# Filter weight parts on other engines, gating slots woven elsewhere, and a split wait in a hybrid encoder layer

## The edit

Three things. In the head, the products and copies that make the weight parts move from GpSimd and VectorE to VectorE and ScalarE, in another order; the hidden result is split in three pieces instead of two, one hidden output goes into the steps, and the loads of `deltaRow` and the table are issued after the second tile of x. In the second result, gating slots 64 to 67 run between the five early gate tiles, and the rest of the slots four places earlier. In the first loop, TensorE's first k transform waits for 17 units, and the 18th unit and `st_e` are waited for behind it.

```diff
@@ -331,14 +331,15 @@
             sp.dma_start(out=fw2, in_=fw2_d).then_inc(small_ld, 16)
             sp.dma_start(out=w3[0:64, :], in_=fw3_d).then_inc(w3_ld, 16)
             sp.dma_start(out=w3[64:128, :], in_=fw3_d).then_inc(w3_ld, 16)
-            sp.dma_start(out=deltaRow, in_=rowp_d[:, R_DELTA:R_DELTA + 512].partition_broadcast(128)
-                         ).then_inc(filt_ld, 16)
-            sp.dma_start(out=tabj[:, 0:896], in_=tabS_d.rearrange("p a b -> p (a b)")).then_inc(filt_ld, 16)
             for i in range(NT):
                 wait_past(sp, xt_ld[i % 8], 16 * (i // 8))
                 if i == 14:
                     sp.wait_ge(f_wp, 2)
                 sp.dma_start(out=xt[i], in_=x[i * 128:(i + 1) * 128, :]).then_inc(xt_ld[i % 8], 16)
+                if i == 1:
+                    sp.dma_start(out=deltaRow, in_=rowp_d[:, R_DELTA:R_DELTA + 512].partition_broadcast(128)
+                                 ).then_inc(filt_ld, 16)
+                    sp.dma_start(out=tabj[:, 0:896], in_=tabS_d.rearrange("p a b -> p (a b)")).then_inc(filt_ld, 16)
                 if i == 3:
                     sp.dma_start(out=gpmRow, in_=rowp_d[:, R_GPM:R_GPM + 1024].partition_broadcast(128)
                                  ).then_inc(norm_ld, 16)
@@ -477,12 +478,6 @@
             pl.wait_ge(small_ld, 80)
             for o in range(2):
                 pl.memset(fsum[o], 0.0).then_inc(f_ss, 1)
-            pl.wait_ge(w3_ld, 32)
-            pl.wait_ge(f_wa, 1)
-            pl.tensor_tensor(out=w3, in0=w3, in1=WH, op=ALU.subtract).then_inc(f_wp, 1)
-            pl.wait_ge(f_wm, 1)
-            pl.tensor_tensor(out=WL[0:64, :], in0=w3[0:64, :], in1=WM[0:64, :], op=ALU.subtract).then_inc(f_wp, 1)
-
             for w in range(32):
                 pl.wait_ge(f_sq, w + 1)
                 for d in range(2):
@@ -581,8 +576,8 @@
             def filter_products(w):
                 s, o = w // 2, w % 2
                 cols = slice(s * 128, s * 128 + 128)
-                if w % 16 == 0:
-                    pe.wait_ge(f_hs, 4 * (w // 16) + 4)
+                if w in (0, 8, 16):
+                    pe.wait_ge(f_hs, w // 2 + 4)
                     pe.wait_ge(f_sin, 17 + w // 16)
                 for d in range(2):
                     wc = slice(o * 1024 + d * 512, o * 1024 + d * 512 + 512)
@@ -752,15 +747,18 @@
 
             def first_loop_and_third_projection():
                 pe.wait_ge(tab_ld, 48)
-                pe.wait_ge(hy_ob, 18)
-                pe.wait_ge(st_e, 16)
+                pe.wait_ge(hy_ob, 17)
                 for g in range(34):
                     if g < 32:
                         loop_k(0, g)
                     if g >= 2:
                         loop_inverse(0, g - 2)
+                    if g == 0:
+                        pe.wait_ge(st_e, 16)
                     if g < 32:
                         loop_z(0, g)
+                    if g == 0:
+                        pe.wait_ge(hy_ob, 18)
                     if g < 24:
                         hy_late(g)
                     if g >= GATE_G:
@@ -868,10 +866,16 @@
                 for e in range(5):
                     early_gate(e, 0)
                     early_gate(e, 1)
+                    if e == 1:
+                        gate_slot(64)
+                        gate_slot(65)
+                    elif e == 3:
+                        gate_slot(66)
+                        gate_slot(67)
                 for n2 in range(18):
                     if n2 < 16:
                         inverse_step_two(16 + n2)
-                    gate_slot(64 + n2)
+                    gate_slot(68 + n2)
                     if 1 <= n2 < 7:
                         early_gate(5 + (n2 - 1) // 2, (n2 - 1) % 2)
                     if n2 == 2:
@@ -1018,6 +1022,14 @@
                 eight = stats[:, S_SS1 + 8 * b:S_SS1 + 8 * b + 8]
                 act(eight, eight, AF.Sqrt, 1.0 / D, epsT[:, 0:1]).then_inc(n_sd, 1)
 
+            def filter_weights(part):
+                if part == 0:
+                    ac.wait_ge(f_wa, 1)
+                    ac.copy(out=WL[64:128, :], in_=WH[64:128, :]).then_inc(f_wa, 1)
+                else:
+                    ac.wait_ge(f_wp, 1)
+                    ac.copy(out=WM, in_=w3).then_inc(f_wm, 1)
+
             def hidden_high(g):
                 c = slice(1024 * g, 1024 * g + 1024)
                 ac.wait_ge(f_q, 2 * g + 4)
@@ -1025,9 +1037,12 @@
 
             def hidden_layers():
                 act(nrc[:, 0:1], epsT[:, 0:1], AF.Sin)
-                for layer in range(2):
-                    for ch in range(2):
-                        hidden_layer(layer, ch)
+                hidden_layer(0, 0)
+                hidden_layer(0, 1)
+                filter_weights(0)
+                hidden_layer(1, 0)
+                filter_weights(1)
+                hidden_layer(1, 1)
                 hidden_high(0)
 
             def filter_exp(s):
@@ -1084,7 +1099,7 @@
                         filter_evict(w - ALAG - 1)
                     if w < 32 and w % 2 == 0:
                         filter_exp(w // 2)
-                    if w == 1:
+                    if w == 3:
                         hidden_high(1)
                     if 1 <= w < 33:
                         filter_square(w - 1)
@@ -1330,42 +1351,42 @@
                     ve.tensor_copy(out=WH, in_=w3).then_inc(f_wa, 1)
                 elif part == 1:
                     ve.wait_ge(f_wa, 1)
-                    ve.tensor_copy(out=WL[64:128, :], in_=WH[64:128, :]).then_inc(f_wa, 1)
+                    tt(w3, w3, WH, ALU.subtract).then_inc(f_wp, 1)
                 else:
-                    ve.wait_ge(f_wp, 1)
-                    ve.tensor_copy(out=WM, in_=w3).then_inc(f_wm, 1)
-
-            def hidden_split(g, part):
-
-                c = slice(1024 * g, 1024 * g + 1024)
+                    ve.wait_ge(f_wm, 1)
+                    tt(WL[0:64, :], w3[0:64, :], WM[0:64, :], ALU.subtract).then_inc(f_wp, 1)
+
+            def hidden_split(t, part):
+
+                c = (slice(0, 512), slice(512, 1024), slice(1024, 2048))[t]
+                r2 = rH[64:128, 0:c.stop - c.start]
                 if part == 0:
-                    ve.wait_ge(f_q, 2 * g + 4)
+                    ve.wait_ge(f_q, 4 if t < 2 else 6)
                     ve.tensor_copy(out=HL[0:64, c], in_=h2T[:, c]).then_inc(f_hs, 1)
                 elif part == 1:
-                    ve.wait_ge(f_hs, 4 * g + 1)
-                    tt(rH[64:128, :], h2T[:, c], HL[0:64, c], ALU.subtract).then_inc(f_hs, 1)
+                    ve.wait_ge(f_hs, 4 * t + 1)
+                    tt(r2, h2T[:, c], HL[0:64, c], ALU.subtract).then_inc(f_hs, 1)
                 elif part == 2:
-                    ve.wait_ge(f_hs, 4 * g + 2)
-                    ve.tensor_copy(out=HM[64:128, c], in_=rH[64:128, :]).then_inc(f_hs, 1)
+                    ve.wait_ge(f_hs, 4 * t + 2)
+                    ve.tensor_copy(out=HM[64:128, c], in_=r2).then_inc(f_hs, 1)
                 else:
-                    ve.wait_ge(f_hs, 4 * g + 3)
-                    tt(HL[64:128, c], rH[64:128, :], HM[64:128, c], ALU.subtract).then_inc(f_hs, 1)
+                    ve.wait_ge(f_hs, 4 * t + 3)
+                    tt(HL[64:128, c], r2, HM[64:128, c], ALU.subtract).then_inc(f_hs, 1)
 
             def hidden_layers():
                 biases()
                 hidden_in(0, 0)
+                hidden_in(0, 1)
                 filter_weights(0)
-                hidden_in(0, 1)
-                filter_weights(1)
                 hidden_out(0, 0)
                 hidden_out(0, 1)
                 hidden_in(1, 0)
-                filter_weights(2)
+                filter_weights(1)
                 hidden_in(1, 1)
                 hidden_out(1, 0)
+                filter_weights(2)
                 for part in range(4):
                     hidden_split(0, part)
-                hidden_out(1, 1)
 
             def x_scale(i):
                 if i % 8 == 0:
@@ -1457,8 +1478,13 @@
                 for w in range(STEPS):
                     if w < 32:
                         filter_scale(w)
-                    if 1 <= w < 5:
-                        hidden_split(1, w - 1)
+                    if w == 0:
+                        hidden_out(1, 1)
+                    elif w < 3:
+                        hidden_split(1, 2 * w - 2)
+                        hidden_split(1, 2 * w - 1)
+                    elif w < 7:
+                        hidden_split(2, w - 3)
                     if w in X_AT:
                         x_scale(X_AT.index(w))
                     if w - 2 in X_AT:
@@ -1590,12 +1616,14 @@
 
             def second_result():
                 ve.wait_ge(st_p, 32)
+                for t in range(64, 68):
+                    gate_slot(t)
                 for n2 in range(17):
                     if n2 < 16:
                         ve.wait_ge(iv_p, 16 + n2 + 1)
                         wait_past(ve, zo_t, n2 - 1)
```

(2 more changed lines are left out.)

## The program it belongs to

```python
xn = rmsnorm(x, g_pre_mix)
p_a, p_b, p_g = split(xn @ w_in)                       # 1024, 1536, 2048 columns
u, v = split(gelu(p_a)); v = layernorm(v, v_gain)
y_a = u * (w_s @ v per 128-token chunk and head group + b_s)
# implicit filters, shared by all sequences
h = sin(f1 * (feats @ w1 + b1)); h = sin(f2 * (h @ w2 + b2))
h = (h @ w3) * (exp(-t * deltas) + 0.05)               # 2048 x 2 orders x 2 directions x 512
h = h * rsqrt(sum(h * h) + EPS)
x1, x2, v = split(short_conv(p_b))                     # width 3, centred
z = x1 * fft_conv(v, h[0]); z = x2 * fft_conv(z, h[1]) # two-sided, with a skip
m = (sigmoid(p_ga) * (y_a @ w_out_a) + sigmoid(p_gb) * (z @ w_out_b)) @ w_o
h = x + rmsnorm(m, g_post_mix)
out = h + rmsnorm(relu(rmsnorm(h) @ w_ff1) ** 2 @ w_ff2, g_post_ffn)
```

## Where the time went without the edit

| | |
|---|---|
| three runs, us | 1173.33, 1204.08, 1288.76 (median 1204.08) |
| the profiled execution, us | 1171.78 |
| its span on the slowest core, us | 1170.0 (cores 1163.6 to 1170.0) |
| granted TensorE clock by core | 0.978 to 0.987 |
| TensorE busy | 1059.1 us, 91% |
| ScalarE, VectorE, GpSimd busy | 585.3 (50%), 502.2 (43%), 148.4 us (13%) |
| DMA | 162.07 MB, mean 139 GB/s |
| chain that ended last | TensorE 73%, VectorE 8%, issue 7%, ScalarE 7%, DMA 3%, GpSimd 2% |

### Its profile

How to read it: one execution, slowest core, us unless ns; L and a number is a source line. 1 busy time by engine, 2 the same in 40 slices (tenths; PEclk the granted TensorE clock), 3 DMA queues, 4 the chain that set the end, 5 groups by cost and what they waited for, 6 DMA issues and landing times.

```text
span 1170.0 us, 16873 instructions; the slowest of 8 cores (1163.6 to 1170.0 us)
## 1 busy us (share of the span) xinstructions
PE 1059.1 (91%) x5318; PEld 479.5 (41%) x5318; DVE 502.2 (43%) x669; ACT 585.3 (50%) x865; POOL 148.4 (13%) x136
## 2 busy tenths in 40 slices
PE   2587988989887898799999999999999999999997
PEld 0133444434333343344444444444444444444443
DVE  5789554559754885454434675401100100010011
ACT  3896764858845665412222587831462056116600
POOL 3489820000000110202110000000000000000000
PEclk9899998989998999899999999999999999999999
DMA  8449885449656892597980659942442244125201
GB/s 250 135 89 210 145 153 96 143 119 233 151 183 204 183 219 90 134 115 135 157 118 5 228 159 227 211 129 72 143 154 81 90 144 150 67 72 180 91 25 47
DMA packets 109992, 162.07 MB, mean 139 GB/s; under 512 B 23018, under 2 KB 72654, under 8 KB 109396
## 3 DMA queue, kind: packets, MB, share of 16 engines
q1 hardware_dynamic: 61412, 126.14, 32.9%
q0 software_dynamic: 48496, 34.87, 23.4%
HBM read 151.81 MB, written 48.23 MB: 171 GB/s over the span
## 4 chain that ended last, share of the span: by engine, by line
PE 73%; DVE 8%; issue 7%; ACT 7%; DMA 3%; POOL 2%; DVEq 0%; SPq 0%; ACTq 0%; POOLq 0%
PE ps L966 19%; PE ps L951 18%; PE ps L654 5%; PE ps L914 4%; PE ps L918 4%; DVE arena L1288 4%; PE ps L929 3%; PE ps L902 3%; PE ps L906 2%; ACT arena L995 2%; DVE arena L1285 2%; POOL arena L490 2%; PE ps L785 1%; PE ps L786 1%; PE ps L861 1%
## 5 line engine op out<-in xcount | busy, mean ns | idle before, releaser
L951 PE MATMUL ps<-arena 128*128 128x512 bf16 x1024 | 225.7, 379 | 4.1 <-ACT arena L1238 1.9
L966 PE MATMUL ps<-arena 128*128 128x512 bf16 x1024 | 221.7, 379 | 0.0
L995 ACT ACTIVATE arena<-ps 128x512 bf16<-128x512 f32 (+2 forms) x208 | 131.0, 630 | 146.7 <-PE ps L914 90.7
L1285 DVE TENSOR_TENSOR arena<-ps,arena 128x1024 bf16<-128x1024 f32 (+2 forms) x144 | 132.8, 926 | 116.0 <-ACT arena L995 84.3
L1297 DVE RECIPROCAL stats<-stats 128x1 f32<-128x1 f32 (+1 forms) x50 | 8.1, 161 | 391.0 <-ACT stats L995 391.0
L951 PEld LDWEIGHTS ps<-arena 128*128 128x128 bf16 x1024 | 99.3, 98 | 123.5 <-issue 6.9
L966 PEld LDWEIGHTS ps<-arena 128*128 128x128 bf16 x1024 | 100.2, 98 | 120.8
L998 ACT ACTIVATE tabj<-ps 128x1024 bf16<-128x1024 f32 x32 | 32.8, 1024 | 210.5 <-PE ps L966 198.3
L995 ACT ACTIVATE ps<-ps 128x512 f32<-128x512 f32 x128 | 74.7, 583 | 48.6 <-PE ps L951 48.2
L490 POOL TENSOR_TENSOR arena<-arena 128x512 f32<-128x512 f32 x64 | 88.2, 1378 | 30.7 <-ACT arena L995 23.6
L1285 DVE TENSOR_TENSOR arena<-arena 128x512 bf16<-128x512 f32 (+4 forms) x89 | 80.8, 908 | 12.5 <-DVE arena L1288 5.5
(11 more groups left out here) (153 smaller groups left out, 1285.0 us busy)
## 6 DMA issues: line engine op xcount, KB each, us to landing
arena<-wff_bf_scratch SPq DMA_DIRECT2D x64, 512.0 KB, 3.4
arena<-x SPq DMA_DIRECT2D x32, 512.0 KB, 12.2
dk<-arena SPq DMA_DIRECT2D x32, 256.0 KB, 5.4
wff_bf_scratch<-w_ff POOLq DMA_DIRECT2D x16, 512.0 KB, 11.0
dz<-arena SPq DMA_DIRECT2D x32, 256.0 KB, 2.2
arena<-dk SPq DMA_DIRECT2D x32, 256.0 KB, 6.2
arena<-dz SPq DMA_DIRECT2D x32, 256.0 KB, 6.1
bd<-arena SPq DMA_DIRECT2D x32, 256.0 KB, 5.8
```

The source lines that it names most:

```text
L951: m = pe.matmul(psb(ff1_bank(tb, f)), w1b[n % 3][:, k, (f % 2) * 128:(f % 2) * 128 + 128], hnT[:, k, tb * 512:(tb + 1) * 512], start=(k == ...
L966: m = pe.matmul(psb(2 * s + half), fT[:, f, q * 128:(q + 1) * 128], wff2[:, f, half * 512:(half + 1) * 512], start=(f == 0), stop=(f == 31))
L995: return ac.activation(out=o, in_=in_, func=func, bias=bias, scale=scale)
L1285: return ve.tensor_tensor(out=o, in0=a, in1=b, op=op)
```

## Timing with the edit

Change in run time: -0.47%.

| | before | after |
|---|---|---|
| median of six runs, us | 1174.29 | 1167.74 |
| ratio, 95% interval | | 0.9953 [0.994, 0.9965] |
| the profiled execution, us | 1171.78 | 1167.73 |
| its span on the slowest core, us | 1170.0 | 1166.2 |
| TensorE busy on that core, us | 1059.1 | 1063.9 |

The kernel is faster by 0.47%, 5.5 us of 1173. The first three runs before held two disturbed ones, hence their median of 1204.08; the ratio leaves such runs out.

A forecast was written before the change was run, and what follows sets the result against it. TensorE, busy 91% of the span, was taken as the bound, so only its waits could give time back. Head 4, first loop 1 and second result 2 make 7 us of 1172, about 1165; predicted 1166, range 1155 to 1196.

The forecast's parts named there:

- The head: Before the first filter product: that product starts near 29 instead of 35.20, 6 us earlier, of which 4 us are kept.
- What was to be given back: In the first steps: the last hidden output and second split, about 5 us, stand among the scalings; some lead returns.
- The named way to the slower side: Moved loads hold the first product, splits stall TensorE through the first eight steps: head costs about 10 us, making 1182.
- The first loop: First k pair, 0.87 us at the high clock, moves into TensorE's 4.38 us wait for the eighteenth unit: 1 us.
- The second result: TensorE waits 2.37 us for a gating product queued behind statistics on VectorE; the woven slots give 2 us.

## Review

### Why the prediction was right in its sum, and which term missed

The main cause of the 5.5 us (ratio 0.9953 [0.994, 0.9965]) is that the work of the weight parts went from GpSimd and VectorE to VectorE and ScalarE: the two subtractions left GpSimd, and the two copies left VectorE. With this alone (and the second hidden input ahead of the weights' first copy) the kernel took 0.9957 [0.9941, 0.9974] of the time before, the whole effect of the head (0.9958 [0.9943, 0.9974]) and nearly that of the whole change. How the time divides between the copies and the subtractions is not settled. With one copy moved to ScalarE and both subtractions left on GpSimd the kernel took 0.9968 [0.9955, 0.9981], which is 3.7 us less. Its first product came 1.3 us earlier where all the weight parts made it 5.3, and its first projection 2.7 us earlier where they made it 5.4. The subtractions on VectorE with the copies left there were not tried.

- **The head: forecast 6 us earlier at the first product, 4 us kept.** The first product came 6.4 us earlier on the median of the cores (28.6 for 35.0), and with the head alone the kernel gained 4.9 us, with an interval from 3.1 to 6.7. The estimate of 2.4 us for a subtraction on VectorE was 2.28. That VectorE's copy of 4.01 us and a later group of three outputs (4.81 us) ran slowly beside GpSimd's subtractions was read rightly from the trace, but the copy is not a 4 us operation. With only the order on VectorE changed, so that the copy started 0.05 us ahead of GpSimd, it took 0.69 us and the four outputs behind it 6.62 instead of 2.88; the kernel took 1.0008 [0.9995, 1.0021]. With the copy moved to ScalarE and the subtractions left on GpSimd, the outputs took 6.55 us. Each time one VectorE operation lasted until GpSimd's had ended, and only where the subtractions too had left GpSimd did the hold go, for two operations of 2.28 us.
- **What was to be given back: the smaller first split and the moved hidden output.** That some of the lead returns was right. Without them, and with the table loads in their old place, the first product comes 1.4 us later (29.7 for 28.3), and the first projection no later (113.7 for 114.2). The named way to the slower side, that the moved loads would hold the first product, did not come true: it started at 28.6 us.
- **A loss that was not named.** Of 4.8 us of lead at the first projection 2.3 were left at the end of the second. The stage between took 118.0 us on four cores (granted clock 0.99) and about 121 on four (0.96) before, and 120.3 to 122.7 after (0.96 and 0.94). It needs no cause in the change: all three lengths turned up in the kernel whose only change was in the second result, a stage that comes later, and 117.8 and 122.5 with the weight parts alone.
- **The first loop: forecast 1 us.** Measured alone 0.9988 [0.9975, 1.0], 1.4 us, not clear of nothing. The first two products of the k spectrum came out of the wait of 4.38 us, and a wait of 3.3 us for the load of `dz` took its place. The first product of the z spectrum came 1.2 us nearer to the end of the projection. The two k products, put at 0.87 us at the high clock, took 0.60 us there (238.00 to 238.60) when moved; before, at 0.58 and 0.63 us each, they held TensorE for 0.81 us ahead of z.
- **The second result: forecast 2 us.** This is the term that missed. Measured alone 1.0004 [0.999, 1.0019], nothing. The wait for the gating product fell by 1.9 us (4.1 to 2.2) on each core, as argued, but I looked at VectorE's queue and not at ScalarE's: the gating matmul that was moved forward waits 1.3 us for a copy behind ScalarE's fourth sigmoid, and the waits for the loads of `bd` grew by about 0.8 us. TensorE's waits over the stage sum to 8.7 us before and to 8.5 with the slots woven alone, on the mean of the cores.
- **The sum: forecast 7 us below the profiled 1172, measured 5.5 us below the runs before.** 4 + 1 + 2 stands against 4.9 + 1.4 - 0.5 = 5.8, each of the three measured alone. That the sum came so near is in part luck: the second result gave 2.5 us less than forecast, and the head and the first loop 0.9 and 0.4 more.

### What to carry to other kernels

A VectorE operation that takes several times what its equal takes elsewhere, and ends just after a GpSimd operation ends, may be held and not slow. Put it ahead and see: here the wait passed to the next operation, and the time stayed (1.0008). What ends the hold is to move the GpSimd operation, here for half its duration on VectorE. Taking work off VectorE's chain helps beside it: one copy given to ScalarE was worth 3.7 us with the hold still there. And read a small lead from all cores, and early: marks of one program agreed within 0.2 us at the head, and differed by up to 3.4 us at 454 us. When a wait on one engine is taken away by doing work earlier, ask each other engine in that work's chain whether it is free then; here VectorE was idle, and ScalarE and a load were not.

### What the runs showed of the hardware

An operation of VectorE beside one of GpSimd was held until the other ended, and not slowed in proportion. Two kinds of operation showed it. A 64x2048 bf16 copy took 4.01 us when it started after GpSimd's 4.05 us subtraction, and 0.69 us when it started 0.05 us ahead. A 128x512 float32 product with both inputs in the core's memory took 4.43 us beside a subtraction (13.98 to 18.41), 4.36 us in the kernel with one copy on ScalarE, and 0.69 us alone. Each held operation ended 0.54 to 0.56 us behind GpSimd's. GpSimd's subtraction grew in turn: it took 4.56 us with the copy ahead of it and 4.36 us behind a product that had started 0.23 us before it, instead of 4.05. The Trainium skill, SBUF — State Buffer, section Who interferes with whom, has it as an exclusive lock: "Issue order, not op shape, decides who blocks." The traces agree in both orders: the copy took 4.01 us behind GpSimd's operation and 0.69 us ahead of it.

The second projection's stage, 635 to 647 recorded matmuls in each of these rows, has three lengths that go with the granted clock and differ between cores of one execution. From the windows of single cores (stretch; us, busy us and count of TensorE, its weight loads, VectorE, ScalarE, GpSimd; granted clock; DMA share; GB/s), before on core 0, and after on cores 1 and 0:

```profile
118.80:236.80 118.00, 107.58 (x646) 51.90 (x645) 62.65 (x99) 77.08 (x80) 32.06 (x31) 0.99 0.64 131
```

```profile
114.80:235.10 120.30, 109.61 (x647) 52.57 (x646) 62.77 (x99) 77.24 (x80) 32.04 (x31) 0.96 0.59 129
...
114.20:236.90 122.70, 112.06 (x647) 53.20 (x646) 62.74 (x99) 77.19 (x80) 32.02 (x31) 0.94 0.56 126
```

And with the slots alone, whose program is that of before up to here, on cores 0 and 2:

```profile
118.80:236.70 117.90, 106.71 (x635) 51.89 (x646) 62.73 (x99) 77.16 (x80) 32.04 (x31) 0.99 0.60 131
...
117.90:240.30 122.40, 111.89 (x646) 53.07 (x645) 62.74 (x99) 77.18 (x80) 32.04 (x31) 0.94 0.54 126
```

The work is the same, VectorE's and ScalarE's busy time too; TensorE's grows by 2 to 5 us, as more of it runs at 1.2 GHz instead of 2.4. A stage of 120 us thus moves by 2.3 to 4.7 us without any change to it, nearly as much as this change is worth. Why a core gets one or the other was not tried.
